# Joining the first twelve attention rounds of a two-block kernel by two

**Trace summary.** The page is one execution under the profiler, slowest core; times in us unless marked ns, Lnnn a source line. Parts: engine busy times, 40 slices in busy tenths (PEclk is TensorE's granted clock), DMA queues, the critical chain, the costliest instruction groups (busy, mean ns, idle before and its releaser), DMA issues.

```text
span 1341.6 us, 17461 instructions
## 1 busy us (share of the span) xinstructions
PE 1327.0 (99%) x6892; PEld 1104.7 (82%) x6892; DVE 826.3 (62%) x1171; ACT 628.6 (47%) x911; POOL 54.7 (4%) x73
## 2 busy tenths in 40 slices
PE   9999999999999999999999999999999999999998
PEld 6787877898888888889888778788898888888886
DVE  5679875785554443235535554444877856666897
ACT  6646768553333333223434555333734333434764
POOL 0000000000001111111000000000000500000000
PEclk9999999999999999999999999999999999999999
DMA  9834412423367676776232111233504625323763
GB/s 375 313 125 150 148 50 85 151 80 141 141 193 194 181 190 174 202 186 168 82 112 76 67 63 67 71 100 120 189 17 176 256 94 142 110 99 114 227 205 132
DMA packets 55152, 193.46 MB, mean 144 GB/s; under 512 B 6368, under 2 KB 8672, under 8 KB 53664
## 3 DMA queue, kind: packets, MB, share of 16 engines
q1 hardware_dynamic: 46448, 156.04, 34.0%
q0 software_dynamic: 8624, 36.31, 10.7%
HBM read 184.46 MB, written 28.05 MB: 158 GB/s over the span
## 4 chain that ended last, share of the span: by engine, by line
PE 93%; DVE 4%; ACT 1%; issue 1%; DMA 0%; SPq 0%; DVEq 0%; ACTq 0%
PE banks L693 25%; PE banks L697 25%; PE banks L694 25%; PE banks L1450 3%; PE banks L1449 3%; PE banks L1448 3%; PE banks L1014 1%; PE banks L857 1%; PE banks L997 1%; PE banks L868 1%; PE banks L860 1%; PE banks L1269 1%; PE banks L1305 1%; DVE w_lo L2092 1%; PE banks L985 1%
## 5 line engine op out<-in xcount | busy, mean ns | idle before, releaser
L693 PE MATMUL banks<-h_hi,w_hi 128*128 128x512 f32 (+1 forms) x1208 | 457.4, 380 | 0.2 <-issue 0.2
L694 PE MATMUL banks<-h_hi,w_lo 128*128 128x512 f32 (+1 forms) x1208 | 453.4, 377 | 0.0
L697 PE MATMUL banks<-h_lo,w_hi 128*128 128x512 f32 (+1 forms) x1208 | 448.9, 377 | 0.2 <-DVE h_lo L2559 0.2
L2092 DVE TENSOR_TENSOR w_lo<-raw_w,w_hi 128x1024 fp32r<-128x1024 f32 (+2 forms) x212 | 248.8, 1179 | 231.0 <-ACT w_hi L1486 230.8
L1486 ACT ACTIVATE w_hi<-raw_w 128x1024 fp32r<-128x1024 f32 (+2 forms) x212 | 211.4, 1003 | 188.5 <-PE banks L697 161.5
L693 PEld LDWEIGHTS banks<-h_hi,w_hi 128*128 128x128 f32 x1208 | 227.3, 188 | 46.3 <-issue 5.6
L694 PEld LDWEIGHTS banks<-h_hi,w_lo 128*128 128x128 f32 x1208 | 227.4, 188 | 40.3
L697 PEld LDWEIGHTS banks<-h_lo,w_hi 128*128 128x128 f32 x1208 | 224.4, 188 | 42.6 <-DVE h_lo L2559 0.5
L693 PE MATMUL banks<-a_hi,w_hi 128*128 128x512 f32 (+1 forms) x198 | 72.5, 366 | 0.0
L694 PE MATMUL banks<-a_hi,w_lo 128*128 128x512 f32 (+1 forms) x198 | 72.4, 365 | 0.0
L697 PE MATMUL banks<-a_lo,w_hi 128*128 128x512 f32 (+1 forms) x198 | 72.3, 365 | 0.0
(11 more groups left out here) (361 smaller groups left out, 1994.3 us busy)
## 6 DMA issues: line engine op xcount, KB each, us to landing
raw_w<-in_w_ffn_up SPq DMA_DIRECT2D x44, 512.0 KB, 4.3
raw_w<-in_w_up SPq DMA_DIRECT2D x44, 512.0 KB, 4.1
down_sums<-in_w_down POOLq DMA_DIRECT2D x40, 512.0 KB, 5.2
raw_w<-down_sums SPq DMA_DIRECT2D x25, 512.0 KB, 4.2
raw_w<-in_ada_rows SPq DMA_DIRECT2D x24, 512.0 KB, 3.8
early<-in_ada_turned SPq DMA_DIRECT2D x8, 1024.0 KB, 17.5
raw_w<-in_w_gates SPq DMA_DIRECT2D x16, 512.0 KB, 3.2
raw_w<-in_w_ffn_down SPq DMA_DIRECT2D x16, 448.0 KB, 4.2
```

The lines of the kernel that those rows point to most:

```text
L693: e.matmul(dst, lhs_hi, rhs_hi, start=first, stop=False)
L694: e.matmul(dst, lhs_lo, rhs_hi, start=False, stop=False)
L697: return e.matmul(dst, lhs_hi, rhs_lo, start=False, stop=last)
L2092: e.tensor_tensor(lo[:, 0:n], raw[:, i % RAW, 0:n], hi[:, 0:n].bitcast(F32), ALU.subtract).then_inc(s_lo, 1)
```

**Timings so far.**

| what | before |
|---|---|
| time, median of 3 | 1343.01 us (1342.87 to 1343.36) |
| profiled execution, its own time | 1342.94 us |
| its span in the trace | 1341.6 us |
| TensorE (PE) busy, share of the span | 1327.0 us, 99% |
| VectorE (DVE) busy | 826.3 us, 62% |
| ScalarE (ACT) busy | 628.6 us, 47% |
| TensorE on the chain that ended last | 93% |
| PE, DVE, ACT busy in the 20 us from 110 us | 20.00, 18.30, 11.47 us |
| PE, DVE, ACT busy in the 20 us from 150 us | 20.00, 18.26, 16.02 us |
| granted TensorE clock, throughout the attention | 1.00 |

**Computes.**

```python
def block(args):
    qblk, kidx, m, bidx = args
    kb = jnp.take(k, kidx, axis=2)
    vb = jnp.take(v, kidx, axis=2)
    s_loc = jnp.einsum("bhqd,bhkd->bhqk", qblk, kb).astype(jnp.float32) * scale
    s_loc = s_loc + jnp.take(rpb_flat, bidx, axis=1).astype(jnp.float32)[None]
    s_loc = jnp.where(m[None, None], s_loc, NEG_INF)
    s_ctx = jnp.einsum("bhqd,bhkd->bhqk", qblk, k_ctx).astype(jnp.float32) * scale
    p = jax.nn.softmax(jnp.concatenate([s_loc, s_ctx], axis=-1), axis=-1).astype(v.dtype)
    return (jnp.einsum("bhqk,bhkd->bhqd", p[..., :span], vb)
            + jnp.einsum("bhqk,bhkd->bhqd", p[..., span:], v_ctx))
```

**Change tried.** The first twelve rounds are taken by two. The values of the two rounds before, and then both scores, stand at the start of a joined round; ScalarE's four exponents stand directly behind the scores in the list, both factors and the scalings at 0.3 of the joined round, both turns at 0.72, and the values at the start of the next one. An even round has banks 0 and 1 for its scores and later its turn, an odd one banks 2 and 3. The last four rounds (a pair of heads, `LAST_HEADS` = 12) stay single and keep the old banks. A few ScalarE and VectorE steps of the seam between the two are placed anew.

```diff
--- before.py
+++ after.py
@@ -186,6 +186,10 @@
 ROUND_WEIGHTS = [1.2] * 4 + [1.05] * 8 + [0.8, 1.2] + [0.7] * 4
 
 
+JOINED = (AC - 1) * CBLK
+EXPONENTS_AT, FACTORS_AT, TURNS_AT = (0.0, 0.0), (0.3, 0.3), (0.72, 0.72)
+
+
 def mixer_order(first):
 
 
@@ -250,18 +254,36 @@
             done += fill[at][0]
             at += 1
 
+    def fill_to_both(first, part):
+        fill_to(first + int(2 * part), 2 * part % 1) if part < 1.0 else fill_to(first + 1, 1.0)
+
     pairs = AC * CBLK
-    for i in range(pairs + 2):
+    for i in range(0, JOINED, 2):
+        fill_until(f"q{i // CBLK}")
+        if i == 0:
+            fill_to(0, 0.2)
+        else:
+            order += [("values", i - 2), ("values", i - 1)]
+        order += [("scores", i), ("scores", i + 1)]
+        for kind, parts in (("exponents", EXPONENTS_AT), ("factors", FACTORS_AT), ("turn", TURNS_AT)):
+            for n, part in enumerate(parts):
+                fill_to_both(i, part)
+                order.append((kind, i + n))
+        fill_to_both(i, 1.0)
+    for i in range(JOINED, pairs + 2):
         if i < pairs:
             fill_until(f"q{i // CBLK}")
-            if i == 0:
-                fill_to(0, 0.2)
+        if i == JOINED:
+            order += [("values", i - 2), ("values", i - 1)]
+        if i < pairs:
             order.append(("scores", i))
         fill_to(i, 0.55)
-        if 1 <= i <= pairs:
+        if i == JOINED:
+            order.append(("exponents", i))
+        elif i <= pairs:
             order.append(("turn", i - 1))
         fill_to(i, 1.0)
-        if i >= 2:
+        if i >= JOINED + 2:
             order.append(("values", i - 2))
     return order
 
@@ -317,7 +339,6 @@
         w_lo = sb(whole, "w_lo", [P, KEPT, SLOT], F32R)
         banks = whole.enter_context(nc.psum_tensor("banks", [P, 8, T], F32))
         bank = [banks[:, b, :] for b in range(8)]
-        score_banks, turned_banks = banks[:, 0:2, :], banks[:, 2:4, :]
 
         with ExitStack() as modulated:
             silu_row = sb(modulated, "silu_row", [P, D])
@@ -595,6 +616,17 @@
         TAP_PRODUCTS = 124
         PAIRS = [(c, b) for c in range(AC) for b in range(CBLK)]
 
+        def scores_at(i):
+
+            return 2 * (i % 2) if i < JOINED else 0
+
+        def turned_at(i):
+
+            return 2 * (i % 2) if i < JOINED else 2
+
+        def both_banks(at):
+            return banks[:, at:at + 2, :]
+
         def last_two_bank(n, half):
 
             return 1 + 2 * half + n
@@ -978,25 +1010,26 @@
                 c, b = PAIRS[i]
                 e.wait_ge(s_q, c + 1)
                 e.wait_ge(s_k, 2 * c + 2)
+                at = scores_at(i)
                 for n in range(2):
-                    free(n)
+                    free(at + n)
                 span = slice(SPAN_START[b] * ROWS, (SPAN_START[b] + SPAN) * ROWS)
                 for n, part in enumerate((low, high)):
-                    e.matmul(bank[n][:, 0:ROWS * SPAN], q_loc[part, c, b * P:(b + 1) * P], k_loc[part, c, span], start=True, stop=True)
+                    e.matmul(bank[at + n][:, 0:ROWS * SPAN], q_loc[part, c, b * P:(b + 1) * P], k_loc[part, c, span], start=True, stop=True)
                 for n, part in enumerate((low, high)):
-                    e.matmul(bank[n][:, ROWS * SPAN:T], q_loc[part, c, b * P:(b + 1) * P], k_ctx[part, c, :], start=True,
+                    e.matmul(bank[at + n][:, ROWS * SPAN:T], q_loc[part, c, b * P:(b + 1) * P], k_ctx[part, c, :], start=True,
                              stop=True).then_inc(s_scores, 1)
-                freed[0] = freed[1] = (s_exp, 2 * i + 2)
+                freed[at] = freed[at + 1] = (s_exp, 2 * i + 2)
 
             def turn_over(i):
-                u = i % 2
+                u, at = i % 2, turned_at(i)
                 for n in range(2):
-                    free(2 + n)
+                    free(at + n)
                     e.wait_ge(s_probs, 2 * i + n + 1)
                     for s in range(T // P):
-                        done = e.transpose(bank[2 + n][:, s * P:(s + 1) * P], probs[u][:, n, s * P:(s + 1) * P], identity)
+                        done = e.transpose(bank[at + n][:, s * P:(s + 1) * P], probs[u][:, n, s * P:(s + 1) * P], identity)
                 done.then_inc(s_over, 1)
-                freed[2] = freed[3] = (s_copied, i + 1)
+                freed[at] = freed[at + 1] = (s_copied, i + 1)
 
             def weighted(i):
                 c, b = PAIRS[i]
@@ -1598,7 +1631,7 @@
                 if i >= 2:
                     e.wait_ge(s_over, i - 1)
                 for n in range(2):
-                    e.activation(probs[u][:, n, :], bank[n][:, :], ACT.Exp, bias=soft[:, u, n:n + 1],
+                    e.activation(probs[u][:, n, :], bank[scores_at(i) + n][:, :], ACT.Exp, bias=soft[:, u, n:n + 1],
                                  accum_out=soft[:, u, 2 + n:3 + n]).then_inc(s_exp, 1)
 
             def normalised(i):
@@ -1611,7 +1644,7 @@
                 e.wait_ge(s_over, i + 1)
                 if i >= 2:
                     e.wait_ge(s_values, 2 * (i - 1))
-                e.activation(probs_t[i % 2][:, :, :], turned_banks[:, :, :], ACT.Copy).then_inc(s_copied, 1)
+                e.activation(probs_t[i % 2][:, :, :], both_banks(turned_at(i)), ACT.Copy).then_inc(s_copied, 1)
 
             def attended(i):
                 c, b = PAIRS[i]
@@ -1641,8 +1674,7 @@
                     elif group[0] == "u":
                         e.wait_ge(s_sg_turned, 2)
                         e.activation(rows_of(sg_out[:, c, :]), out, ACT.Gelu_apprx_tanh).then_inc(s_gelu_u, 1)
-                if group != "a1":
-                    prepare(t + 4)
+                prepare(t + 4)
 
             def gate_copied(half, b):
                 e.wait_ge(s_sg_turned, half + 1)
@@ -1670,28 +1702,28 @@
 
             for kind, *of in MIXER:
                 if kind == "scores":
-                    if of[0] == 0:
-                        exponents(0)
-                    elif of[0] not in (LAST_HEADS, LAST_HEADS + 1):
+                    if of[0] > LAST_HEADS + 1:
                         normalised(of[0] - 1)
                         if of[0] == len(PAIRS) - 1:
                             prepare(W["out"] + AMONG_LAST_ROUNDS[0] + 4)
+                elif kind == "exponents":
+                    exponents(of[0])
+                    if of[0] == LAST_HEADS:
+                        mixed_hi(2)
+                        mixed_hi(3)
+                        normalised(LAST_HEADS)
+                elif kind == "factors":
+                    normalised(of[0])
                 elif kind == "turn":
                     if of[0] == len(PAIRS) - 1:
                         normalised(of[0])
                         prepare(W["out"] + AMONG_LAST_ROUNDS[1] + 4)
-                    else:
+                    elif of[0] >= LAST_HEADS:
                         exponents(of[0] + 1)
-                    if of[0] == 0:
-                        prepare(W["v0"] + 1)
-                    if of[0] == LAST_HEADS - 1:
-                        mixed_hi(2)
-                        mixed_hi(3)
                     copy_over(of[0])
-                    if of[0] == LAST_HEADS - 1:
-                        normalised(LAST_HEADS)
                 elif kind == "values":
-                    attended(of[0])
+                    if of[0] != LAST_HEADS - 1:
+                        attended(of[0])
                 elif kind == "product":
                     group, t, j, b, last = of
                     if last:
@@ -1716,7 +1748,6 @@
                 elif kind == "group_square":
                     e.wait_ge(s_gmean, CC + 1)
                     e.activation(group_std[:, :], bank[of[1]][:, 0:CC * TT * 2], ACT.Sqrt, bias=col("eps")).then_inc(s_groot, 1)
-                    normalised(LAST_HEADS - 1)
                 elif kind == "group_spread":
                     c, b = of
                     e.wait_ge(s_gnorm, c + 1)
@@ -1724,6 +1755,8 @@
                                  bias=col("cv_norm_b", c)).then_inc(s_cv_out, 1)
                     e.wait_ge(s_cv_out, c + 1)
                     split_hi(cv_acc[:, c, :], h_hi[:, AC + SC + c, :], s_mix_hi)
+                    if c == CC - 1:
+                        attended(LAST_HEADS - 1)
                 elif kind == "out":
                     o, t, j, b, last = of
                     if last and o not in AMONG_LAST_ROUNDS:
@@ -2277,12 +2310,13 @@
             def softmax(i):
                 c, b = PAIRS[i]
                 u, v = i % 2, SPAN_OFFS.index(SPAN_START[b] - WIN * b)
-                local = score_banks[:, :, 0:ROWS * SPAN]
+                both = both_banks(scores_at(i))
+                local = both[:, :, 0:ROWS * SPAN]
                 e.wait_ge(s_bias[c % 2], 16 * (c // 2 + 1))
                 e.wait_ge(s_scores, 2 * i + 2)
                 step(e.tensor_tensor(local, local, biased[:, c % 2, v, :, :, :, :].rearrange("p h g r c -> p h (g r c)"), ALU.add))
                 then()
```

(11 more changed lines are left out.)

**Estimate beforehand.** TensorE was taken to bound the kernel; 1.6 us of waits and 1.0 us of insertions bounded the gain at 2.6 us, less 0.6 us given back: 2.0 us gained, 1341.0 us, between 1337.0 and 1346.5 us.

**After the run.** Run time went up by 0.95%.

| | before | changed |
|---|---|---|
| time, median | 1343.04 us | 1355.31 us (1354.87 to 1357.97) |
| ratio to before | | 1.0095, 95% interval 1.0078 to 1.0113 |
| profiled execution, its own time | 1342.94 us | 1357.97 us |
| its span | 1341.6 us | 1356.7 us |
| mean granted TensorE clock | 0.999 | 0.994 |

The joined order is 12.3 us slower. The profiled execution is the longest of the changed kernel's; the others had spans of 1353.6 to 1354.3 us at a mean clock of 0.995 to 0.996, so its trace shows somewhat more of the clock's part than the median holds.

What follows compares the result with a forecast made beforehand.

Steps and rivals of the forecast that it cites:

- mostly fit: ScalarE's work behind its exponents, waiting for two softmaxes: product banks emptied mostly in time, giving back some 0.6 us.
- the hold: ScalarE's steps behind its exponents: at least 3.8 us for two softmaxes, with 2.0 us of waiting for factors, 5.8 us.
- The rival: Six joined rounds: held ScalarE empties product banks late, TensorE waits about 1.5 us each, 1349 us; chance of slower 0.22.
- 1.6 us for exponents ahead of scores: TensorE's waits in the rounds for exponents holding banks 0 and 1, 1.0 and 0.6 us, at most 1.6 us gained.
- Fewer insertions: Scores with values, and turns, among other products: 12 insertions instead of 24, about 0.08 us each, about 1.0 us gained.

**Why the prediction was wrong.**

The prediction was a gain of 2.0 us (1341.0 us, 1337.0 to 1346.5 us). The kernel took 1355.31 us instead of 1343.04 us.

**The main cause.** In the joined order ScalarE and VectorE, each bound to its list, wait for each other's steps, and there is too little TensorE work between a step and the one that needs it. TensorE's waits in the attention grew from 3.3 to 12.8 us in the profiled executions, 9.5 us of the 15.1 us between their spans; the fallen clock behind the four longest slowed it by another 6.8 us. ScalarE stood 23.3 us for maxima instead of 4.1 us, VectorE 25.6 us for rounded weights instead of 13.8 us. Both parts of the change cost: the early exponents alone, with single rounds, took 1352.24 us (+9.0 us), and the joining alone (with its new banks and seam), at the old distance from scores to exponents, 1359.37 us (+16.1 us). Together they cost less than the sum, 12.3 us. It is hardly VectorE's load: with 30.6 us of its convolution work cut away in both kernels, the joined one was still 10.2 us slower than the single one (1351.58 against 1341.36 us). That the distance counts is shown at two places: with 2.1 us of products moved ahead of the first product of the gating (another branch of the block), its wait fell by 2.05 us, and likewise at the seam to the single rounds, where the joined order ends. Which of the shifted steps starts each of the other waits is read from the trace, not tried one by one.

**The step that failed** is the sentence that ScalarE's new order would "mostly fit", because two banks of products alternate, and give back 0.6 us. In its place TensorE's waits grew by 9.5 us in the trace, and the clock took 6.8 us, for which the sum had no term. The 0.6 us was worked out from one consumer alone, the banks that ScalarE empties behind the products, and only one of the eight waits was of that kind (2.48 us, for the keys' copy behind the exponents). Even there the sizes were off: the hold was put at 5.8 us against 5.5 us for a group of 24 products; the copy came 4.6 us late, but the group in the other bank was of half width and lasted 3.0 us. The others were at turns, at the values, at the gating and at the seam to the single rounds, whose distance the prediction never compared with the time of the steps ahead of them. At the seam this could have been read from the new list: between the scores of round 12 and of round 13 stands only 1.97 us of other TensorE work, while the softmax and the exponents between them took until 4.2 us behind the first scores' end (221.31 to 225.50 us). With the values of rounds 10 and 11 put back between the two, some 1.8 us of work, that wait fell from 2.29 to 0.74 us.

**The rival was named and under-priced.** A loss by a held ScalarE stood there at 1349 us, as a bank wait of about 1.5 us in each of six rounds. The waits came in other places, and the price left out the clock. Before, the clock stayed at 1.00 through the attention; the prediction took this as given, though no wait of TensorE there was longer than 1.0 us.

**What was right.** TensorE bounds the kernel, and waits left little to gain: 3.3 us in the attention, of which the prediction counted the 1.6 us for exponents ahead of scores. One of those, 1.0 us, went, and so did 0.7 us for queries that it hadn't counted. Fewer insertions were forecast to give 1.0 us; waits and clock together make 1.2 us more than the span grew, which agrees with that. The pair of kernels with the convolution work cut leaves the same 1.2 us (7.8 us more of waits and 3.4 us of clock against 10.0 us of span), and early exponents with single rounds, where no insertion goes, leave none (5.7 and 3.4 us against 10.0 us). No run changes the insertions alone.

**Moving single steps doesn't mend it.** With the exponents 0.15 of a joined round later, the waits of 2.48 and 2.52 us went and one of 4.49 us came: 1354.67 us, no difference. With distance given back at the gating and the seam, 3.6 us of waits went there and 2.0 us came back at a turn and at the queries: 1352.94 us, 2.4 us won. Filling the four long waits with unread matmuls kept the clock up and shortened the profiled span by 4.2 us, but the median by 0.8 us only; in the profiled execution a later wait grew by 1.8 us, and part of the 4.2 us is that these two executions are the longest of one kernel and the shortest of the other. How much of the median's 12.3 us is the clock therefore stays open.

The Trainium skill, page "TensorE: Matmul & The Clock Gate", section "Architectural detail: the array is 16× 32×32, not 1× 128×128", says that ScalarE's and VectorE's queues are strictly first in, first out. The trace agrees: the keys' copy, whose last matmul ended at 112.13 us, ran at 116.74 us, right behind the fourth exponent of 116.08 us.

**What to carry to other kernels.**

Before steps of several engines are joined, go through every consumer, not only the one that looks tight: compare the TensorE work between a step and its use in the new list with the time of all steps that stand ahead of it in the other engines' lists, including those that wait for each other in turn, and take the length of the very group that stands between, not that of a usual one. An engine with idle time can still be late: its idle time is then the wait for another list's order, and taking its load away doesn't help. Price a new TensorE wait of about 2 us with what the clock may take behind it, here 1.7 us.

**What the runs showed of the hardware.**

- Waits of 2.29 to 2.63 us were followed by a fall of the granted clock from 2.4 to 1.2 GHz in the changed kernel (a 128x512 matmul every 0.43 us instead of 0.23 us), about 1.7 us lost each time. The length of one wait doesn't decide it: with the taps cut, a wait of 1.90 us was followed by a fall and one of 2.29 us was not; in the kernel with distance given back, one of 2.56 us was not; with early exponents and single rounds, one of 1.19 us was, 1.2 us behind another of 0.65 us. Behind the wait of 4.49 us the clock was 0.57 over 8 us, 3.4 us lost.
- A fall isn't always lost time: at one place where the next wait is for ScalarE, a TensorE that ran slower waited less (0.65 us behind a fall, 2.41 us without it).
- An fp32 matmul of 128x128 shows as two records of some 0.12 us from start to start (18 in 2.17 us), so a filler of n such matmuls lasts twice what n records do.
